# A longest-chain tie rule and another transfer rate in the list schedule of a hybrid decoder layer

**Profiler page.** One profiled execution on the slowest core, in us unless ns is written; L12 is line 12 of the kernel. 1 busy time (PEld: TensorE's weight loads), 2 busy tenths in 40 slices (PEclk: granted clock), 3 DMA queues, 4 the chain that ended last, 5 costly groups with the idle time before them and its releaser, 6 DMA issues.

```text
span 3530.0 us, 51494 instructions; the slowest of 8 cores (3523.2 to 3530.0 us)
## 1 busy us (share of the span) xinstructions
PE 3288.7 (93%) x17705; PEld 1622.5 (46%) x17705; DVE 1462.3 (41%) x2250; ACT 1148.2 (33%) x2296; POOL 680.3 (19%) x292
## 2 busy tenths in 40 slices
PE   3889999998889999999989999999988999999999
PEld 1334444454554444444444444454555444444444
DVE  2222225467665443222242313355666544513233
ACT  3301114557663323110133010265676413310100
POOL 0132222000011342211201120200000132321210
PEclk9899999999999999999999999999999999999999
DMA  8243433102113443322272121201111144421312
GB/s 267 85 149 103 143 120 120 37 26 61 49 40 104 139 158 99 108 72 72 84 227 83 61 96 49 84 25 37 49 37 49 59 160 139 134 96 48 128 40 96
DMA packets 267908, 328.99 MB, mean 93 GB/s; under 512 B 8034, under 2 KB 239960, under 8 KB 267656
## 3 DMA queue, kind: packets, MB, share of 16 engines
q1 hardware_dynamic: 267656, 325.70, 28.9%
HBM read 308.90 MB, written 16.78 MB: 92 GB/s over the span
## 4 chain that ended last, share of the span: by engine, by line
PE 83%; issue 4%; ACT 4%; DVE 4%; DMA 1%; POOL 1%; SPq 1%; DVEq 0%; ACTq 0%; POOLq 0%
PE ps L253 83%; DVE arena L253 3%; ACT t L253 1%; ACT arena L253 1%; ACT u L253 1%; SPq L253 1%; POOL arena L253 1%; DVE t L253 1%; DMA stg<-ffn_w 1%; ACT tiny L253 1%; DVE u L253 0%; DMA stg<-w_mod 0%; POOL wb L253 0%; ACT L253 0%; DMA h<-x 0%
## 5 line engine op out<-in xcount | busy, mean ns | idle before, releaser
L253 PE MATMUL ps<-u,wb 128*128 128x512 bf16 x8512 | 1933.5, 385 | 82.2 <-DVE arena L253 42.7
L253 PEld LDWEIGHTS ps<-u,wb 128*128 128x128 bf16 x8512 | 829.0, 99 | 1095.5 <-issue 155.6
L253 ACT ACTIVATE t<-ps 128x512 bf16<-128x512 f32 (+1 forms) x544 | 323.7, 597 | 1751.4 <-PE ps L253 1702.5
L253 PE MATMUL ps<-arena 128*128 128x512 bf16 (+4 forms) x3568 | 784.2, 368 | 34.3 <-POOL arena L253 25.4
L253 POOL CAST wb<-stg 128x2048 bf16<-128x2048 f32 x224 | 399.6, 1799 | 2058.2 <-PE ps L253 1903.2
L253 DVE TENSOR_TENSOR arena<-ps,t 128x512 bf16<-128x512 f32 x416 | 286.9, 691 | 973.2 <-PE ps L253 962.9
L253 PEld LDWEIGHTS ps<-arena 128*128 128x128 bf16 (+1 forms) x3568 | 337.5, 101 | 422.5 <-issue 87.1
L253 DVE TENSOR_TENSOR h<-ps,h 128x512 f32<-128x512 f32 x448 | 307.6, 690 | 406.2 <-PE ps L253 406.1
L253 POOL TENSOR_TENSOR arena<-stg,gsh 128x2048 bf16<-128x2048 f32 x44 | 198.7, 4517 | 602.1 <-PE ps L253 296.1
L253 PE MATMUL ps<-wb,u 128*128 128x256 bf16 x1792 | 221.7, 273 | 3.8 <-ACT arena L253 3.1
L253 ACT ACTIVATE t<-t 128x512 f32<-128x512 f32 (+2 forms) x304 | 177.9, 611 | 50.0 <-DVE t L253 39.5
(11 more groups left out here) (76 smaller groups left out, 1692.2 us busy)
## 6 DMA issues: line engine op xcount, KB each, us to landing
stg<-ffn_w SPq DMA_DIRECT2D x132, 1024.0 KB, 5.9
stg<-w_in SPq DMA_DIRECT2D x66, 1024.0 KB, 5.2
stg<-w_mod SPq DMA_DIRECT2D x29, 1024.0 KB, 6.0
h<-x SPq DMA_DIRECT2D x32, 512.0 KB, 9.6
stg<-w_branch_gla SPq DMA_DIRECT2D x16, 1024.0 KB, 7.9
stg<-w_out SPq DMA_DIRECT2D x16, 1024.0 KB, 6.0
y<-h SPq DMA_DIRECT2D x32, 512.0 KB, 3.1
stg<-w_in SPq DMA_DIRECT2D x16, 512.0 KB, 5.1
```

Of the source, the lines that this page charges most:

```text
L253: r = getattr(eng, it["fn"][0])(**it["fn"][1])
```

**Timings so far.**

- time, median of 3: 3530.52 us (3529.05 to 3803.99)
- profiled execution, own time: 3531.87 us
- its span (slowest core): 3530.0 us
- spans of the 8 cores: 3523.2 to 3530.0 us
- PE busy: 3288.7 us (93%)
- weight loads (PEld), overlapping PE: 1622.5 us (46%)
- DVE / ACT / POOL busy: 1462.3 / 1148.2 / 680.3 us
- HBM traffic of the core: 92 GB/s over the span

**Task.**

```python
u = modulate(rms_norm(h, g_ffn1), sh1, sc1)            # h: (16, 2048, 1024)
h = h + 0.5 * (1 + gt1) * swiglu(u, w1, w3, w2)        # D_FF = 2816
u = modulate(rms_norm(h, g_mix), sh2, sc2)
h = h + (1 + gt2) * token_mixing(u, w_in, ...)
u = modulate(rms_norm(h, g_ffn2), sh3, sc3)
h = h + 0.5 * (1 + gt3) * swiglu(u, w1', w3', w2')
# token_mixing: 12 heads of dilated sliding-window attention in 3 groups
# (window, dilation) = (128, 1), (512, 4), (2048, 16), mixed by their softmax sums;
# beside it chunked gated linear attention, 4 heads, state 128 x 256;
# sigmoid gates merge the two branches, then one output projection.
# the nine vectors sh, sc, gt come from silu(c) @ w_mod + b_mod
```

**Change tried.** For each unit a number `bl` is worked out: the estimated time of the longest chain of dependences from its start to the end of the program, with 0.15 us for each hand-over. Where two units of an engine can start at the same estimated time, the one with a `bl` more than 3.0 us longer now goes first; before, the first in program order did. The search therefore no longer stops at the first unit that can start at once. The simulated transfers run at 230 GB/s instead of 190 GB/s. The operations, tiles, buffers and engines stay; their order on each engine may not.

```diff
+        bl = [0.0] * nu
+        succ = [[] for _ in range(nu)]
+        for k in range(nu):
+            for d in udeps[k]:
+                succ[d].append(k)
+        for k in sorted(range(nu), key=lambda k: -units[k][0]):
+            bl[k] = cost[k] + max([bl[q] + 0.15 for q in succ[k]], default=0.0)
         queue = {e: [k for k in range(nu) if eng[k] == e] for e in self.ENG}
...
                     if tab[k] is not None and tab[k] != cur:
                         st += 1.3
-                    if bk is None or st < bk[0] - 1e-9:
+                    if bk is None or st < bk[0] - 1e-9 or (st < bk[0] + 1e-9 and bl[k] > bl[bk[2]] + 3.0):
                         bk = (st, pos, k)
-                    if st <= free[e]:
-                        break
...
-                bw = max(bw, st) + n / 190e3
+                bw = max(bw, st) + n / 230e3
                 done[k] = bw + 2.0
```

**Estimate beforehand.** The prediction took TensorE to bound the kernel, busy 3288.7 of 3530.0 us. It summed 3530 - 25 (waits recovered) + 13 (given back) = 3518 us, range 3480 to 3552 us.

**After the run.** Run time went down by 2.3%.

The kernel after takes 3449.41 us (median), the kernel before 3531.05 us: ratio 0.9767, 95% interval 0.9752 to 0.9782, so 2.3% faster, some 82 us. The forecast was 3518 us, with a range of 3480 to 3552.

The account below looks back on a forecast made before the run.

Parts of the forecast that it names:

- TensorE bounds the kernel: Whole kernel: TensorE is busy 3288.7 of 3530.0 us; only the idle 241 us and cycles lost to a lower clock can move.
- no operation goes away: Whole kernel: the change removes and adds no operation, so TensorE's busy time stays but for the clock.
- The clock: Granted clock of 0.96 in the two mixing stretches and 0.91 at the second sequence's start; no term in the sum.
- A quarter of 102 us: TensorE's waits for VectorE's writes to the arena (71.2 us) and t (31.2 us): about 25 us recovered.
- 13 given back: 13 us lost again: eight PSUM banks mostly keep the order within 48 units, and earlier cores leave less to weave.
- The place: Woven stretches: score matmuls, bias and exponential, or recurrent-state links overtake equally ready dense projections, which then fill the gap.
- makes few orders better: Simulated transfer rate of 230 GB/s: near the 225 and 236 GB/s of DMA-bound stretches, so few orders improve.
- The counter-case: Stage ends: dense work used up early bares the cores' latency; half of the mixing stretches' 76 idle us again, about 3568 us.
- The first 100 us: Start of the kernel: 63 us of idle time under transfers whose order the schedule cannot change; at most a few us gained.

**Why the prediction was wrong.**

The main cause of the 82 us is the tie rule, which shortened TensorE's idle time in mixing: alone it took the kernel from 3525.6 to 3476.7 us, 49 us. With the new rate in place the whole rule gave 51.5 us, and its choices on ScalarE's queue alone 25. Beside it the new rate, a change of one constant, was worth 30 us alone. The forecast was 3518 us, a gain of 12. The step that failed is the size of that gain: TensorE's waits were to give 25 us and take 13 back, the rate and the clock nothing.

- **TensorE bounds the kernel, and only its idle time and its clock can move: right.** Its 17705 matmuls stayed; its idle time fell by 55.3 us, its busy time by 29.0 us. That no operation goes away was not quite so: eight loads of ScalarE's function tables did, 1.28 us each.
- **The clock was named and then left out of the sum.** Idle stretches before came with a lower granted clock (0.97 in the linear attention, 0.83 at the start of the second sequence: means of stretches at 2.4 GHz, 1.0, and at 1.2 GHz, 0.5). An estimate from the means: at 0.977 the 3530.0 us held 81 us lost to the clock (3530.0 x 0.023), at 0.983 the 3445.7 us hold 59 (3445.7 x 0.017). One stall shows the pair: after TensorE had stood 3.7 us for GpSimd, the granted clock was 0.76 over the next 7 us, and the same 800 matmuls took 178.1 us with the stall and 172.7 without it, 5.4 us. The missing term is some 22 us by the clock, 29 by busy time.
- **A quarter of 102 us of TensorE's waits for VectorE was to be recovered, 25 us, and 13 given back: mis-sized.** These waits, for VectorE's writes to the arena and to the buffers t, fell from 71.2 + 31.2 to 37.4 + 25.9 us, 39 us and not 25. What came back was 7 us, in waits for ScalarE's writes to the arena (6.5 to 13.8 us). The two mixing stretches went from 539.6 to 519.4 and from 550.5 to 526.6 us.
- **The place was mostly wrong.** The prediction saw long chains overtaking dense projections, which is TensorE's queue. With the rate in place, the rule on TensorE's queue alone gave 10 us, on ScalarE's alone 25, on ScalarE's and VectorE's 32, and TensorE's 19 more on top. With the rule on ScalarE's queue alone TensorE's waits for VectorE's arena writes fell from 69.4 to 42.8 us, and those for ScalarE's rose from 6.5 to 17.5: 15.6 us less together. How ScalarE's choices did this is not isolated, since the schedule then moves instructions of TensorE and VectorE too. One part can be named: before, six scans of VectorE were slowed down beside a GpSimd cast, and right behind each TensorE waited 1.3 to 1.6 us, 8.2 us together; with ScalarE's rule no scan is slow any more.
- **The rate "makes few orders better": wrong, it made 30 us.** Few orders changed, but these mattered. Three pairs exchanged on GpSimd, six instructions, gave 18 us alone (3525.6 to 3507.5). In each a cast that waited for TensorE stood ahead of a chunk of w2 whose data came first, and TensorE then waited for the chunk. The Trainium skill, "PSUM — Partial Sum Buffer", section "Engine vs sequencer instructions", says that GpSimd's queue is strictly first in, first out; the trace agrees, the chunk started only behind the cast and its 12.21 us of waiting. Most of the other 12 us came where the second sequence starts: 177.3 to 165.4 us, where TensorE's waits for normalised tiles of x halved (13.8 to 6.9 us). Which of the moved instructions did that was not isolated; two of seven loads of ScalarE's function tables went away there as well.
- **The counter-case, the cores' latency bare at the ends of the stages, about 3568 us, did not come.** The hand-over from attention to linear attention even shrank: its 4.7 us stall broke into gaps of at most 1.3 us. ScalarE's rule alone left 4.35 us of it; it needed VectorE's too.
- **The first 100 us stayed, as forecast:** TensorE was busy 35.9 us of them after, 37.0 before.

How the 49 us of the rule divide among ScalarE, VectorE and TensorE depends on the order in which the parts are added (TensorE 10 us or 19), so they are shares, not separate prices; the rule on VectorE alone was not run. Which single choice on ScalarE counts most stays open.

**What to carry to other kernels.**

When TensorE waits for an engine, look one engine further: what that engine was itself held by, and what stood ahead in its queue. In an in-order queue, an instruction that waits for a buffer should not stand ahead of one whose data is there: six instructions exchanged on GpSimd gave 18 us here, more than the tie rule on TensorE's whole queue, 10 us. When a wait gets shorter, check that it has not come back under another engine's name. And count a stall on TensorE with the slower clock behind it: here 3.7 us of standing cost 5.4.

**What the runs showed of the hardware.**

A VectorE scan slowed down beside GpSimd. Before, 6 of 32 scans on core 3 took 2.1 to 2.7 us, each with 1.0 to 1.6 us of a GpSimd cast within its span; the other 26 took 1.21 to 1.23 us and had none. After, no scan met a cast and all 32 took 1.21 to 1.23 us. The groups of the two pages' forms, x32 | busy, mean ns, before:

```profile
L253 DVE TENSOR_TENSOR_SCAN t<-rmask,t 128x512 f32<-128x512 bf16 x32 | 46.3, 1448 | 9.9 <-ACT t L253 6.0 <-ACT tiny L253 3.9
```

and after:

```profile
L258 DVE TENSOR_TENSOR_SCAN t<-rmask,t 128x512 f32<-128x512 bf16 x32 | 39.1, 1221 | 9.4 <-ACT t L258 5.3 <-ACT tiny L258 4.0
```

The Trainium skill, "SBUF — State Buffer", section "Summary: rules for kernel authors", says that a VectorE operation with two SBUF inputs and a GpSimd operation that reads SBUF block each other fully, the second until the first is done. The trace agrees: the extra time of the slow scans, 0.9 to 1.5 us, is close to the overlap with the cast. In all six the cast had begun first. It is 7.2 us of VectorE's time (46.3 - 39.1). Right behind each of the six TensorE waited for VectorE's writes to the arena, 1.31 us five times and 1.60 us once, so by an estimate nearly all of it lay on TensorE's path; no run changed the meeting alone.
